# A gated-attention and pooling trunk on one core: the output product in seven-product form, joined with the mixing product into one stage of 48 steps

## The chip, the cores and the metric

One core of a Trainium2 chip runs one launch of the kernel. The metric is the device time of that launch in microseconds. TensorE (PE) does the matmuls, VectorE (DVE), ScalarE (ACT) and GpSimd (POOL) work element by element, and SyncE (SP) issues nearly all transfers (DMA). Engines run their own instruction streams in order and meet at semaphores.

## The reference

The input x is 2048 tokens by 1024 channels, all data fp32. Two layers, each followed by a layer norm of `sqrt(2)*x + y`:

```python
# layer 0: chunked gated linear attention (4 heads), silu gate, output projection
# layer 1: pooling mixer
h = x @ w_in                                  # 1024 -> 2 * 2048
u, z = split(h, [2048])
p = causal_mean(u, windows 2, 4, 8, 16 in four groups of 512 channels) - u
m = (einsum('btgc,gcd->btgd', p, w_grp) + b_grp) * scale
y = (m * silu(z)) @ w_out                     # 2048 -> 1024: the output product
x = layernorm(sqrt(2) * x + y)
```

## The kernel before, in words

Five stages follow each other: `prepare`, `project`, `attend_and_norm`, `pool_mix`, `pool_out_and_norm`.

`prepare` multiplies the group matrix into the first half of pool_w_in and stores the result (`w_fused`) in DRAM. Pooling runs over tokens and can be done after that product, so `pool_mix` computes u' and z as one product of the layer input and then pools u'.

Every fp32 product is made of rounded parts: an operand is split into `hi` (an fp32r copy, ACT) and `lo` (the rest, DVE), and `split_product` (lines 188 to 192) adds three fp32r matmuls, hi\*hi, hi\*lo and lo\*hi. A matmul has a 128x128 stationary operand and 512 moving columns.

`pool_mix` computes a 2x2 block product with seven products in place of eight (Strassen's scheme in Winograd's form). Its blocks: the weights' u and z rows by halves of K = 1024, and two halves of 512 tokens by halves of K. A step i handles one tile m of 128 output channels for half of the tokens: 32 steps are 2 halves of 16 tiles. A step has seven products in the order `ORDER`, each 4 (K tiles) times 3 matmuls, so 84. The moving operands (`x_hi[j]`, `x_lo[j]`, seven blocks of 128x2048) stay for the 16 steps of a half. The stationary ones are made for each step: POOL forms four sums (`weight_sums`), ACT rounds (`hi_part`), DVE subtracts (`lo_part`). The last product of step i frees its buffer for step i+1. DVE also joins products from PSUM with copies that ACT made (`from_p1`), and pools, shifts and gates the tile of the step before (`window`, `centre`, `shift`, `gate`).

At step 16 (`SWITCH`) the second half's moving operands come in from DRAM (`x_terms`) through a ring of four 512 KB buffers; ACT, DVE and POOL turn them into hi and lo (`next_part`, `next_lo`) as the last step of the first half lets go of each.

`pool_out_and_norm` computes the output product as plain split products: 8 blocks of 256 tokens, 16 K tiles, 2 by 2 outputs, 3 matmuls each, so 1536 matmuls. All of pool_w_out is split once in the first block and stays in SBUF; each block's mixed columns are loaded (`m_raw`), rounded and used. It starts after the last mixing step. Residual and layer norm of a block run during the next one.

In `project`, the value product comes first: two halves of 16 token tiles. The first half's raw weights are loaded and split at the start, those of the second when the last tile of the first lets go of them. SP issues these loads in the loop `for n in range(p.V_PREFETCHED, HALVES * KT)`; DVE passes `n == KT` between the two halves (lines 729 to 735). SP has nothing else to do between the two, nor has POOL.

Of the kernel before, what the change touches and what calls it, by code (L numbers as in the profile page):

```python
# [47 lines left out]
class Program:  # L48
# [6 lines left out]
    OUT_PREFETCHED = 4  # L55
    M_RAW, M_PREFETCHED = 4, 4
    QKV_LOADS = 5
    BT = 2 * P

    def __init__(self, nc, ctx, a):  # L60
# [11 lines left out]
        self.x_terms = scratch("x_terms", [PRODUCTS, P, KT // 2, BLK])  # L72

# [42 lines left out]
        self.at = self.rows_at  # L116
        self.out_raw = [self.place(f"out_raw{s}", [P, D]) for s in range(self.ROWS)]
        self.out_raw_loaded = sems("out_raw_loaded", self.ROWS)
# [5 lines left out]
        self.at = self.mix_raw_at  # L124
        self.m_raw = [self.place(f"m_raw{s}", [P, self.BT]) for s in range(self.M_RAW)]
        self.m_loaded = sems("m_loaded", self.M_RAW)
# [24 lines left out]
    def load_pair(self, sp, raw, i):  # L151

        m, s = i % MT, i % 2
# [10 lines left out]
    def prefetch_mix(self, sp):  # L164

        self.load_pair(sp, self.pair_raw0, 0)
        for n in range(self.ROWS_PREFETCHED):
            self.load_rows(sp, n, n // 2 + n % 2 * 4)

    def load_m(self, sp, b, k):  # L170

        sp.dma_start(self.m_raw[k % self.M_RAW][:], self.mixed[k, :, ds(b * self.BT, self.BT)]
                     ).then_inc(self.m_loaded[k % self.M_RAW], DMA)

    def load_out(self, sp, k):

        w_src = self.a["pool_w_out"][0].rearrange("(k p) c -> p k c", p=P)
        sp.dma_start(self.out_raw[k % self.ROWS][:], w_src[:, k, :]).then_inc(self.out_raw_loaded[k % self.ROWS], DMA)

    def prefetch_out(self, sp):  # L180

        for k in range(self.OUT_PREFETCHED):
            self.load_out(sp, k)
        for k in range(self.M_PREFETCHED):
            self.load_m(sp, 0, k)
# [235 lines left out]
def project(nc, p, a):  # L421
# [37 lines left out]
    assert p.at <= p.v_raw_at  # L459
    p.at = sums_at  # L460
# [7 lines left out]
    rank_loaded, gk_loaded = sem("rank_loaded"), sem("gk_loaded")  # L468
    (zeroed, rank_hi, rank_lo, rank_mm, rank_ready, hi, lo, gk_mm, scanned, ln_done, chain,
# [18 lines left out]
    with phase, nc.Block() as block:  # L488

        @block.sync  # L490
        def _(sp):
# [56 lines left out]

            for n in range(p.V_PREFETCHED, HALVES * KT):
# [700 lines left out]
def pool_mix(nc, p, a):  # L1250
# [58 lines left out]
    def group(i):  # L1309
        return i % MT // GT  # L1310
# [793 lines left out]
```

## Time and profile before

| | us |
|---|---|
| time before, median of 3 runs (2060.13 to 2060.49) | 2060.15 |
| the profiled execution's own time | 2062.33 |
| its span in the profile | 2060.6 |
| matmuls of `pool_mix` begin | 1042.0 |
| matmuls of `pool_out_and_norm` begin | 1698.9 |
| TensorE busy over the span | 1958.3 |

The profile is of one execution. Matmuls overlap in the pipeline, so the duration of one (about 390 ns) is longer than the distance between two; the distances are read from start times. The granted clock (PEclk) is the share of full speed, and its two levels are 1.2 and 2.4 GHz.

### The profile page before, as it was taken

Reading aid. Unit: us, or ns where it says so; the run is one execution under the profiler, and the core shown is the slowest. Engines: PE = TensorE matmul, PEld = TensorE weight load, DVE = VectorE, ACT = ScalarE, POOL = GpSimd, SP = SyncE. Lnnn points to the kernel's source line nnn. Section 1 sums busy time; section 2 is a strip of 40 time slices with the busy share of each in tenths; the row PEclk is TensorE's granted clock in tenths of the full one; section 3 lists DMA queues with packets and bytes.
Section 4 is the critical chain, followed back from the end, with each engine's and each line's share of the span. In section 5 each row is a group of like instructions: output and inputs, shape, how many; then the busy total and the mean of one; then the engine's idle time right before and its main releaser. Section 6 shows DMA issues by size and latency. Waiting matters only on the chain. (4 is left out here: it accounts for less than half of the span.)

```text
span 2060.6 us, 25436 instructions
## 1 busy us (share of the span) xinstructions
PE 1958.3 (95%) x9188; PEld 1634.2 (79%) x9188; DVE 1136.8 (55%) x1632; ACT 648.8 (31%) x1037; POOL 248.1 (12%) x183
## 2 busy tenths in 40 slices
PE   8999999999999899999679999969999979999997
PEld 7778887888888788888568888848888868888886
DVE  4330104241423577787666778897778875443345
ACT  4431113132232443333533333343333324111111
POOL 0000000000000000000243453353322300000000
PEclk9999999999999999999889999989999989999999
DMA  7751211423323844543414444242222226323222
GB/s 257 214 174 47 94 56 41 114 77 104 91 76 88 295 156 168 177 162 128 163 52 153 136 154 151 72 153 78 80 89 92 72 85 228 106 88 100 87 87 87
DMA packets 220861, 248.80 MB, mean 121 GB/s; under 512 B 18416, under 2 KB 172400, under 8 KB 220784
## 3 DMA queue, kind: packets, MB, share of 16 engines
q1 hardware_dynamic: 216176, 239.40, 36.3%
q10 hardware_dynamic: 4608, 8.39, 1.1%
q8 instruction: 45, 0.74, 0.2%
q14 instruction: 32, 0.26, 0.0%
HBM read 164.91 MB, written 82.84 MB: 120 GB/s over the span
## 5 line engine op out<-in xcount | busy, mean ns | idle before, releaser
L190 PE MATMUL banks<-m_x_hi,m_w_hi 128*128 128x512 f32 x896 | 352.9, 394 | 33.6 <-DVE m_x_lo L1692 14.7
L191 PE MATMUL banks<-m_x_lo,m_w_hi 128*128 128x512 f32 x896 | 351.6, 392 | 0.0
L192 PE MATMUL banks<-m_x_hi,m_w_lo 128*128 128x512 f32 x896 | 351.4, 392 | 0.0
L190 PEld LDWEIGHTS banks<-m_x_hi,m_w_hi 128*128 128x128 f32 x896 | 170.1, 190 | 70.4 <-issue 35.0
L190 PE MATMUL banks<-o_w_hi,o_m_hi 128*128 128x512 f32 x512 | 200.2, 391 | 13.2 <-DVE o_w_lo L2057 13.2
L190 PE MATMUL banks<-x_hi,h_w_hi 128*128 128x512 f32 x512 | 199.9, 390 | 0.8 <-DVE h_g_out L810 0.8
L191 PE MATMUL banks<-o_w_lo,o_m_hi 128*128 128x512 f32 x512 | 199.9, 390 | 0.0
L192 PE MATMUL banks<-o_w_hi,o_m_lo 128*128 128x512 f32 x512 | 199.7, 390 | 0.0
L192 PE MATMUL banks<-x_hi,h_w_lo 128*128 128x512 f32 x512 | 199.3, 389 | 0.0
L191 PE MATMUL banks<-x_lo,h_w_hi 128*128 128x512 f32 x512 | 199.2, 389 | 0.0
L192 PEld LDWEIGHTS banks<-m_x_hi,m_w_lo 128*128 128x128 f32 x896 | 170.0, 190 | 36.0
L191 PEld LDWEIGHTS banks<-m_x_lo,m_w_hi 128*128 128x128 f32 x896 | 170.1, 190 | 35.0
L1608 POOL TENSOR_TENSOR m_s<-pair_raw 128x512 f32<-128x512 f32 x16 | 20.5, 1280 | 1119.6 <-POOLq L924 1007.0
L1527 ACT ACTIVATE m_w_hi<-m_s 128x512 fp32r<-128x512 f32 x128 | 80.6, 633 | 235.4 <-PE banks L192 233.6
L2051 DVE TENSOR_TENSOR o_m_lo<-m_raw,o_m_hi 128x256 fp32r<-128x256 f32 x128 | 52.4, 423 | 179.2 <-ACT o_m_hi L1997 179.2
L1997 ACT ACTIVATE o_m_hi<-m_raw 128x256 fp32r<-128x256 f32 x128 | 53.3, 416 | 247.7 <-PE banks L192 238.9
L190 PEld LDWEIGHTS banks<-o_w_hi,o_m_hi 128*128 128x128 f32 x512 | 96.6, 189 | 34.2 <-issue 14.0
L190 PEld LDWEIGHTS banks<-x_hi,h_w_hi 128*128 128x128 f32 x512 | 96.1, 188 | 22.1 <-DVE h_g_out L810 2.1
L191 PEld LDWEIGHTS banks<-o_w_lo,o_m_hi 128*128 128x128 f32 x512 | 96.5, 189 | 20.1
L192 PEld LDWEIGHTS banks<-o_w_hi,o_m_lo 128*128 128x128 f32 x512 | 96.5, 189 | 20.0
L192 PEld LDWEIGHTS banks<-x_hi,h_w_lo 128*128 128x128 f32 x512 | 96.1, 188 | 20.0
L191 PEld LDWEIGHTS banks<-x_lo,h_w_hi 128*128 128x128 f32 x512 | 96.1, 188 | 19.7
(220 smaller groups left out, 3533.8 us busy)
## 6 DMA issues: line engine op xcount, KB each, us to landing
m_raw<-mixed SPq DMA_DIRECT2D x128, 128.0 KB, 2.6
p_in<-in_pool_w_in SPq DMA_DIRECT2D x32, 256.0 KB, 4.8
p_rows<-in_x SPq DMA_DIRECT2D x16, 512.0 KB, 5.4
w_fused<-p_out SPq DMA_DIRECT2D x32, 256.0 KB, 4.0
v_tiles<-v_out ACTq DMA_DIRECT2D x32, 256.0 KB, 2.1
h_raw<-in_gla_w_in SPq DMA_DIRECT2D x16, 512.0 KB, 4.1
g_tiles<-h_g_out SPq DMA_DIRECT2D x32, 256.0 KB, 2.3
k<-k_tiles SPq DMA_DIRECT2D x32, 256.0 KB, 4.3
```

The lines of the kernel that those rows point to most:

```text
L190: nc.tensor.matmul(out, a_hi, b_hi, start=first, stop=False, skip_group_check=True)
L191: nc.tensor.matmul(out, a_hi, b_lo, start=False, stop=False, skip_group_check=True)
L192: return nc.tensor.matmul(out, a_lo, b_hi, start=False, stop=last, skip_group_check=True)
L1527: nc.scalar.activation(w_hi[j][:], weights(i, j), ACT.Copy).then_inc(w_hi_done, 1)
L1608: nc.gpsimd.tensor_tensor(s1[:], r[:, KT:KT + HALF_K, :], r[:, KT + HALF_K:2 * KT, :], ALU.add).then_inc(w_summed, 1)
L1997: nc.scalar.activation(m_hi[k % SLOTS][:], m_raw[k % SLOTS][:], ACT.Copy).then_inc(hi, 1)
L2051: nc.vector.tensor_tensor(m_lo[k % SLOTS][:], m_raw[k % SLOTS][:], m_hi[k % SLOTS][:].bitcast(F32), ALU.subtract).then_inc(lo, 1)
```

## The change

`pool_mix` and `pool_out_and_norm` become one stage, `pool_mix_and_out`, of 48 steps with one loop body. Steps 0 to 31 mix as before. Steps 32 to 47 compute the output product in the same seven-product form: a step takes 256 tokens (two blocks of 128, stationary) by the 1024 output columns (two blocks of 512, moving), over half of K = 2048. Steps 32 to 39 take the mixed channels 1024 to 2047 and store the partial result with the residual to DRAM (`partial`); steps 40 to 47 take channels 0 to 1023, add the partial result, and normalise. Moving operands change three times, at steps 16, 32 and 40. The four blocks of them that are sums of pool_w_out blocks are computed on POOL in `project` and go to DRAM (`w_terms`).

At each change of operands, products 0 and 1 of the new set are loaded ahead; each other block is loaded into the place of its own `x_lo` (`x_raw`) once its product in the last step is done, and turned at fixed slots of the program (`HI_TURNED`, `LO_TURNED`). Products 4 and 5 of the first step after a change multiply the raw fp32 operands directly, one fp32 matmul in place of three fp32r ones (`NATIVE`). Two neighbouring steps (15 and 16) take the same tile, so that no new weights are made there, and the order of tiles is a list (`TILES`). The first product is copied by ACT from one PSUM bank to another, where PE adds the second product onto it, in place of DVE additions; a product's ORDER is changed for that, and two small matmuls without use are put ahead of steps 0 and 1.

```diff
+        self.w_terms = scratch("w_terms", [2, P, 4, KT // 2, BLK])
+        self.partial = scratch("partial", [SEQ, D])
@@ project, SyncE
+            def load_out_rows(c):
+                if c >= 2:
+                    sp.wait_ge(out_summed, 4 * (c - 1))
...
+                for r in range(2):
+                    k = first + r * HALF_K
+                    sp.dma_start(out_rows[c % 2][:, r, :], a["pool_w_out"][0][k * P:(k + 1) * P, :]
+                                 ).then_inc(out_rows_loaded[c % 2], DMA)
+            def store_out_terms(c):
+                sp.wait_ge(out_summed, 4 * (c + 1))
+                sp.dma_start(p.w_terms[c // HALF_K, :, :, c % HALF_K, :], out_terms[:]).then_inc(out_stored, DMA)
             for n in range(p.V_PREFETCHED, HALVES * KT):
+                if n == KT + p.V_RAW:
+                    load_out_rows(0)
+                    for c in range(2 * HALF_K):
+                        if c + 1 < 2 * HALF_K:
+                            load_out_rows(c + 1)
+                        store_out_terms(c)
@@ project, GpSimd
+            for c in range(2 * HALF_K):
+                pool.wait_ge(out_rows_loaded[c % 2], (c // 2 + 1) * 2 * DMA)
+                if c:
+                    pool.wait_ge(out_stored, c * DMA)
+                nc.gpsimd.tensor_tensor(t1, b12, b11, ALU.subtract).then_inc(out_summed, 1)
+                nc.gpsimd.tensor_tensor(t3, b22, b12, ALU.subtract).then_inc(out_summed, 1)
...
+                nc.gpsimd.tensor_tensor(t2, b22, t1, ALU.subtract).then_inc(out_summed, 1)
...
+                nc.gpsimd.tensor_tensor(t4, b21, t2, ALU.subtract).then_inc(out_summed, 1)
@@ project, VectorE
                 if n == KT:
...
+                    dve.wait_ge(out_stored, 2 * HALF_K * DMA)
                     nc.vector.memset(rank_w[:].bitcast(F32), 0.0).then_inc(zeroed, 1)
@@ pool_mix_and_out
+    MIX, OUT = 2 * MT, NT
+    STEPS = MIX + OUT
+    SECOND = MIX + OUT // 2
+    LAST_OF_EPOCH = (MT - 1, MIX - 1, SECOND - 1)
+    ORDER = (1, 5, 6, 2, 7, 3, 4)
+    NATIVE = (4, 5)
+    HI_TURNED, LO_TURNED = ({0: (0, 0), 1: (0, 1), 2: (0, 4), 3: (1, -1), 6: (1, 3), 4: (1, 4), 5: (1, 5)},
+                            {0: (0, 0), 1: (0, 1), 2: (0, 4), 3: (1, -1), 6: (1, 3), 4: (1, 4), 5: (2, -1)})
+    TILES = tuple(range(GT, MT)) + (1, 2, 3, 0) + (0,) + tuple(range(KT, MT)) + tuple(range(GT, KT)) + (1, 2, 3)
@@ SyncE
             for i in range(STEPS):
+                s, o, c = set_of(i), i - 1, i - FIRST_CHUNK
+                if follows(o):
+                    sp.wait_ge(product_mm, 7 * o + PRODUCTS)
+                    load_x(epoch(i), PRODUCTS - 1)
+                if i != MT and s + 2 < SETS:
+                    for n in (0, 3, 6):
+                        sp.wait_ge(w_lo_done, parts_to(s, n))
...
+                    load_pair(s + 2)
...
+                if i == MIX:
+                    load_res(MIX)
+                elif i > MIX + 1 and i + 1 < STEPS:
+                    load_res(i + 1)
+                if follows(i):
+                    for n in range(PRELOADED, 5):
+                        sp.wait_ge(product_mm, 7 * i + n + 1)
+                        load_x(epoch(i) + 1, n)
+                if 0 <= o < MIX:
+                    store_mixed(o)
@@ TensorE
+                    pe.wait_ge(*((u2_copied, i + 1) if i < MIX else added(i, 2)))     # product 4 (j == 7)
+                    pe.wait_ge(*((u3_added, i + 1) if i < MIX else added(i, 4)))      # product 6 (j == 4)
...
+                    if native(i, n):
+                        last = nc.tensor.matmul(bank(i, j), weights(set_of(i), j)[:, k, :], x_raw[j][:, k, :],
+                                                start=opens and k == 0, stop=k == HALF_K - 1, skip_group_check=True)
+                    else:
+                        last = split_product(nc, bank(i, j), w_hi[j][:, k, :], w_lo[j][:, k, :], x_hi[j][:, k, :],
+                                             x_lo[j][:, k, :], opens and k == 0, k == HALF_K - 1)
@@ ScalarE
+                if 0 <= o < MIX:
+                    act.wait_ge(product_mm, 7 * o + PRODUCTS)
+                    nc.scalar.activation(z[o % 2][:, N1], bank(o, 4), ACT.Silu).then_inc(silu_n1, 1)
+                    if o == MIX - 1:
+                        nc.scalar.preload_act_table_set("natural_log_exp_and_others")
...
+                nc.scalar.activation(bank(i, 6), bank(i, 1), ACT.Copy).then_inc(seeded, 1)
+                next_hi(i, 0)
+                for turn in turning(HI_TURNED, i, 0):
+                    turn_hi(*turn)
@@ VectorE, output steps: one of these after each product, next_lo (lo_part of the next set) between them
+                if o >= MIX:
+                    add(o, 4, 1, N1, True)
...
+                if o >= SECOND:
+                    norm_moments(o, 0)
+                    norm_moments(o, 1)
...
+                if not mixes:
+                    add(i, 5, 1, N2, True)
...
+                if follow:
...
+                    centre(o)
+                if o >= SECOND:
+                    norm_end(o, 0)
+                if not mixes:
+                    add(i, 6, 0, N2, True)
...
+                if follow:
+                    shift(o)
...
+                    gate(o)
+                for turn in turning(LO_TURNED, i, 3):
+                    turn_lo(*turn)
+                if o >= SECOND:
+                    norm_end(o, 1)
+                if mixes:
+                    add_u3(i)
+                else:
+                    add(i, 7, 1, N2, False)
```

## Rows read from the trace of the kernel before

**Rows 1.** Windows: busy us (x) of each engine, PEclk, DMA share, GB/s.

```profile
1339.00:1393.00 54.00, 35.04 (x130) 27.62 (x129) 50.06 (x40) 23.17 (x30) 28.73 (x13) 0.81 0.45 146
1393.00:1686.00 293.00, 293.00 (x1294) 242.40 (x1292) 225.25 (x278) 98.89 (x164) 77.33 (x55) 1.00 0.23 78
...
1699.00:2051.00 352.00, 350.39 (x1536) 289.32 (x1536) 157.24 (x292) 74.49 (x186) 0.00 (x0) 0.99 0.34 112
```

**Rows 2.** PE's timeline: start us, duration us, instruction, idle time before it.

```profile
1347.78 0.47 PE L190 MATMUL banks<-m_x_hi,m_w_hi 128*128 128x512 f32 x1 [2.03 <-DVE m_u L1766]
1358.83 0.77 PE L190 MATMUL banks<-m_x_hi,m_w_hi 128*128 128x512 f32 x1 [5.36 <-DVE m_z L1821]
1359.39 0.63 PE L191 MATMUL banks<-m_x_lo,m_w_hi 128*128 128x512 f32 x1
1359.82 0.63 PE L192 MATMUL banks<-m_x_hi,m_w_lo 128*128 128x512 f32 x1
...
1387.06 0.77 PE L190 MATMUL banks<-m_x_hi,m_w_hi 128*128 128x512 f32 x1 [11.57 <-DVE m_u L1766]
...
1698.90 0.79 PE L190 MATMUL banks<-o_w_hi,o_m_hi 128*128 128x512 f32 x1 [12.73 <-DVE o_w_lo L2057]
```

**Rows 3.** PE's timeline in a mixing step, the 1st and 28th of 28 matmuls.

```profile
1337.66 0.39 PE L191 MATMUL banks<-m_x_lo,m_w_hi 128*128 128x512 f32 x1
...
1343.78 0.39 PE L191 MATMUL banks<-m_x_lo,m_w_hi 128*128 128x512 f32 x1
```

**Rows 4.** PE's timeline in attention: fp32 matmuls, two records each.

```profile
850.17 0.39 PE L1013 MATMUL banks<-q,k 128*128 128x64 f32 x2
850.39 0.39 PE L1011 MATMUL banks<-q,k 128*128 128x64 f32 x2
...
858.74 1.05 PE L1029 MATMUL banks<-a_scores,v 128*128 128x128 f32 x8
859.63 1.06 PE L1034 MATMUL banks<-q,a_state 128*128 128x128 f32 x8
```

**Rows 5.** POOL's timeline: its sums in a mixing step.

```profile
1505.53 1.28 POOL L1608 TENSOR_TENSOR m_s<-pair_raw 128x512 f32<-128x512 f32 x1 [9.65 <-DVE m_w_lo L1707]
...
1508.81 1.80 POOL L1614 TENSOR_TENSOR m_s<-pair_raw 128x512 f32<-128x512 f32 x1 [0.63 <-DVE m_w_lo L1707]
```

**Rows 6.** DVE's groups, 1393 to 1680 us: busy us, mean ns, idle before.

```profile
L1707 DVE TENSOR_TENSOR m_w_lo<-m_s,m_w_hi 128x512 fp32r<-128x512 f32 x58 | 40.8, 704 | 9.8 <-ACT m_w_hi L1527 9.5
...
L1730 DVE TENSOR_TENSOR m_win_a<-m_h 128x1039 f32<-128x1039 f32 x15 | 18.6, 1242 | 3.0 <-DVE m_h L1774 3.0
L1760 DVE TENSOR_TENSOR m_win_a<-m_z,m_win_b 128x1024 f32<-128x1024 f32 x8 | 17.6, 2203 | 0.3
```

**Rows 7.** DVE's groups, 1699 to 2051 us.

```profile
L2023 DVE SCALAR_TENSOR_TENSOR o_res<-o_x,banks 128x512 f32<-128x512 f32 x31 | 19.4, 681 | 3.9 <-PE banks L192 3.9
...
L2044 DVE TENSOR_TENSOR o_res<-o_res,o_ln_g 128x1024 f32<-128x1024 f32 x15 | 18.4, 1226 | 0.5
```

**Rows 8.** ACT's group, 1042 to 1690 us, that turns moving operands.

```profile
L1536 ACT ACTIVATE m_x_hi<-m_ring 128x1024 fp32r<-128x1024 f32 x14 | 14.6, 1057 | 12.1 <-DMA m_ring<-x_terms 11.7
```

**Rows 9.** DMA issues of the whole run: count, KB each, us from issue to landing.

```profile
pair_raw<-in_pool_w_in SPq DMA_DIRECT2D x16, 512.0 KB, 5.0
...
mixed<-m_win_b SPq DMA_DIRECT2D x16, 512.0 KB, 2.6
```

**Rows 10.** Value product, before its second half: DVE's timeline.

```profile
143.17 0.91 DVE L732 MEMSET h_rank_w<- 128x1024 f32 x1 [0.16 <-issue]
222.63 2.50 DVE L734 TENSOR_TENSOR v_lo<-v_raw,v_hi 128x512 fp32r<-128x512 f32 x4 [78.55 <-ACT v_hi L647]
```

**Rows 11.** The same: ACT's timeline.

```profile
220.90 0.60 ACT L661 ACTIVATE v_out<-banks 128x512 f32<-128x512 f32 x1 [4.84 <-PE banks L192]
```

**Rows 12.** The end: DVE's timeline of the last block.

```profile
2050.64 1.28 DVE L2023 SCALAR_TENSOR_TENSOR o_res<-o_x,banks 128x512 f32<-128x512 f32 x2
...
2056.26 1.22 DVE L2046 TENSOR_TENSOR o_res<-o_res,o_ln_b 128x1024 f32<-128x1024 f32 x1
```

More of the change, by code:

```diff
@@ new lines, in pool_mix_and_out, with set_of, first_step, follows @@
+    x_loaded = [sem(f"x_loaded{n}") for n in range(PRODUCTS)]
+    res_loaded, out_stored = ([sem(f"{n}{s}") for s in range(3)] for n in ("res_loaded", "out_stored"))
+    def set_of(i):
+        return i if i < MT else i - 1
+    def first_step(s):
+        return s if s < MT else s + 1
+    SETS = set_of(STEPS - 1) + 1
+    def follows(i):
+        return i in LAST_OF_EPOCH
+    def native(i, n):
+        return n in NATIVE and i - 1 in LAST_OF_EPOCH
+    def parted(s, n):
+        return not native(first_step(s), n)
@@ L1309, in group, with parts_to, turns_to, turning @@
+    def parts_to(s, n):
+        return sum(parted(c, o) for c in range(s + 1) for o in range(PRODUCTS) if (c, o) <= (s, n))
+    def turns_to(e, n):
+        return PRODUCTS * (e - 1) + TURNS.index(n) + 1
+    def turning(turned, i, slot):
+        return [(epoch(i - later) + 1, n) for n, (later, at) in turned.items() if at == slot and follows(i - later)]
+    def epoch(i):
+        return sum(i > last for last in LAST_OF_EPOCH)
     def group(i):
-        return i % MT // GT
+        return TILES[i] // GT
@@ new lines, in _ @@
+                next_hi(i, 4)
+                if mixes:
+                    act.wait_ge(u3_added, i + 1)
+                    nc.scalar.activation(z[i % 2][:, N2], z[i % 2][:, N2], ACT.Silu).then_inc(silu_n2, 1)
+                for turn in turning(HI_TURNED, i, 4):
+                    turn_hi(*turn)
+                next_hi(i, 5)
+                for turn in turning(HI_TURNED, i, 5):
+                    turn_hi(*turn)
+            for b in range(2):
+                norm_rstd(STEPS - 1, b)
@@ new lines, in _ @@
+                for turn in turning(LO_TURNED, i, 3):
+                    turn_lo(*turn)
+                if o >= SECOND:
+                    norm_end(o, 1)
+                if mixes:
+                    add_u3(i)
+                else:
+                    add(i, 7, 1, N2, False)
+                next_lo(i, 4)
+                for turn in turning(LO_TURNED, i, 4):
+                    turn_lo(*turn)
+                if mixes:
+                    add_c12(i)
+                else:
+                    add(i, 3, 0, N2, False)
```

827 lines of the change are left out of this document (357 added, 470 removed).

## Prediction

> **What bounds the kernel now.** I read the windows by stage first, then TensorE's waits in order of time, then the groups of each other engine. In the mixing stage TensorE is busy all the time apart from 1339 to 1393 us, and in the output stage it is busy for 350 of 352 us [rows 1]. So the end is set by how many matmuls TensorE has and by a few places where it stands. The distance of two matmuls of 512 columns is (1343.78 - 1337.66) / 27 = 0.2267 us [rows 3], so a step of 84 matmuls takes 19.04 us. Other engines matter only where TensorE has to wait for them, and there are four such places behind 1042 us. Three of them are in the change of moving operands at step 16: 2.0, 5.4 and 11.6 us. The fourth is in front of the output stage, 12.7 us [rows 2]. In that fourth one DVE pools and gates the last tile and then turns the first operands of the next stage, with nothing for TensorE to do.
>
> A long wait costs twice. Behind 5.4 us of standing the matmuls come 0.43 us apart (1359.39 to 1359.82), behind 2.0 us they don't [rows 2, 3]: the granted clock, 0.81 in that window [rows 1], has gone from its 2.4 GHz level to 1.2 GHz for a while.
>
> **Matmuls.** The output product had 1536 split matmuls and gets 16 x 84 = 1344. 192 fewer at 0.2267: -43.5 us. All of these stand on the path that sets the end.
>
> **Native fp32 products.** 3 changes x 2 products x 4 K tiles = 24 fp32 matmuls of 512 columns replace 72 split ones (16.3 us). No such matmul is in the trace. The nearest are fp32 with 128 columns: 8 records, which are four matmuls, take 859.63 - 858.74 = 0.89 us, so 0.22 us each; one of 64 columns takes 850.39 - 850.17 = 0.22 us as well [rows 4]. Equal prices at 64 and 128 columns say that at these widths the two weight loads of each can be what counts. The lower bound is then two ordinary passes, 0.453 us, 10.9 us in all (-5.4). The upper one is the price of 128 columns scaled by four, 0.89 us, 21.4 us in all (+5.1). I take +5.1, as 0.22 us is four times the 53 ns that 128 columns would take at 2.4 columns per ns, and the wider row is the nearer one. The Trainium skill ("FP8 and Floating Point Precision", TensorE Precision Notes) says that true fp32 goes through the array in four passes. By that rule the sum would stand at +5.4, and this edit alone is a loss that only a shorter wait can pay.
>
> The two matmuls without use cost 0.43 (the first is at the low clock) + 0.23: +0.7 us.
>
> **The change at step 16.** What goes: the window 1339 to 1393 holds 130 matmuls, 29.5 us worth, so 24.5 us were lost to standing and the low clock [rows 1]. -24.5 us. What comes: I walk the new order with time from the start of the last step of a set. A product ends every 2.72 us. Turning one block of 2048 elements takes ACT 1.9 us (1.06 for 1024 and 0.63 for 512 in this stage, extended [rows 8]) and DVE 2.4 us (twice 1.24 less the overlap, plus contention [rows 6]). Products 0 and 1 are loaded ahead and turned by about 9 and 12 us. Products 2 and 3 are let go at 8.2 and 10.9, land 4 to 5 us later and are turned at about 19 and 24; they are wanted at 24.5 and 27.2. Products 4 and 5 need no turning, only the load. Product 6 is let go at 19.0 and loaded by 24, but ACT and DVE come to it only at their slot after product 3, at 33, and DVE has then done `gate` first and does `add_u3` after it: 37. TensorE wants both at 19.0 + 16.3 + 1.7 (longer native products) = 37. I take +0.3, bounds 0 and 6. DVE is light there: a tile of the first group, no new weights in step 15. If it weren't, product 6 is late first, then the sums of the next step.
>
> **From mixing to output, step 32.** What goes: 12.7 us of standing, and in the output stage 352 - 1536 x 0.2267 = 3.8 us, of which I count 3.5 as gone (low clock, second wait; the rest is the end of the last matmul) [rows 1, 2]: -16.2 us. What comes: DVE finishes the last tile inside step 32, covered by product matmuls. But `load_res(32)` stands in SP's queue behind `load_x` of product 6, and behind `load_pair` (1 MB), which waits until the last `lo` of the set is made. On ACT a Silu and a table load come before that part, so about 3.3 us into the step; the residual's 1 MB is issued at 4.1. 512 KB land in 2.6 to 3.6 us, the second half of a pair in 5.0 [rows 9], so 2 MB in one queue need 7 to 8 us: it lands at 11 to 12. DVE stands at `add(32, 5)`, with `next_lo`, `centre` and `add(32, 6)` queued behind it, and these are done at 14.4. TensorE wants `add(32, 6)` for product 4 at 10.9: 3.5 us. `gate`, `turn_lo` and `add(32, 7)` then come at about 22, 0.6 us late for product 6. With a share for the clock, which fell behind 5.4 us and not behind 2.0: +5.5 us, bounds 0 (residual landed by 5.4) and 10.
>
> **Step 40** has the same turning and a residual that is loaded a step earlier: 0, bounds 0 and 5.
>
> **DVE inside steps.** In steps 41 to 47 DVE has seven `lo_part` (0.70 alone, 0.62 back to back: 4.6 us), six additions (0.68: 4.1), two layer norms (four stats of about 0.65, aggregates, four passes of 1024 at 1.24: 8.0) [rows 6, 7], with gaps 17.0 of 19.04 us. Walked in order, `add(i, 6)` is 0.8 us ahead of TensorE and `add(i, 7)` 0.7. In mixing steps of the fourth group it is 4.6 + 4 x 1.24 + 1.24 + 0.8 + 1.3 to 2.2 + 1.4, about 15 us, and `add_u3` has about 0.5 us to spare. These covers are thin: +2 us for all, bounds 0 and 11.
>
> **The value product.** POOL's sums go into an interval when SP and POOL have nothing to do: from 143.2 to DVE's next subtraction at 222.6 [rows 10]. But DVE's memset now waits for the last store, the eight rounds are a chain (one buffer of sums, each round waits for the store of the one before), and DVE's `v_lo` of the second half stands behind the memset. The chain: first rows 4.9 us, 8 x four sums at 1.34 (1.28 and a start [rows 5]) = 42.9, 8 stores of 1 MB. A 512 KB store takes 2.6 [rows 9], 1 MB between 3.9 and 5.2; I take 4.2, and 0.1 to notice: 34.4. Together 82.2, so 225.4; after the memset (0.9 [rows 10]) `v_lo` starts at 226.3 and ends at 227.0. TensorE is ready at 220.9 + 5.44 = 226.3 [rows 11] and so stands 0.7 us, then 1.7 more, since the next raw block is loaded only when the first two are split. +2.4 us, bounds 0 (3.9) and 13.5 (5.2, with clock loss).
>
> **The end.** After the last matmul there were 10.0 us [rows 12]. The new order does one addition, the passes of one half, the stats and passes of the other: 7.4, and a store of 3.1: +0.5 us.
>
> **Sum.** -43.5 + 5.1 + 0.7 - 24.5 + 0.3 - 16.2 + 5.5 + 0 + 2 + 2.4 + 0.5 = -67.7 us. The profiled execution took 2062.33 (span 2060.6), which gives 1994.6; the median of the runs is 2.2 us lower, and so 1992.5.
>
> **Rivals.**
> *Native products are cheap* (two passes): 10.4 us less, 1982. The equal prices at 64 and 128 columns speak for it, the clean 53 ns x 4 against. 0.10.
> *The chain of output sums is long*: stores of 1 MB share their queue with 1 MB loads and take 5.3 to 7.4 us. 8 x 1.1 to 3.2 more, 2003 to 2018. The first of two loads lands unhindered today, which speaks against. 0.15.
> *Operand changes stall as today*: loads of 1 MB every 2.7 us (up to 390 GB/s) arrive late and each change costs 7 us more, about 2012. The change of today moved 146 GB/s over its 54 us [rows 1], but no row shows such a demand met or missed. 0.12.
> *GpSimd and DVE block each other*: `gate` takes 2203 ns in mixing, and a pass of its shape 1226 without POOL; POOL's third sum takes 1.80 beside it and 1.28 alone [rows 5, 6, 7]. If all 5.1 us of POOL's sums came on top of DVE, the last seven steps would be 22.1 us (+21), eight fourth-group steps 20 (+6), and the changes +10: about 2030. Against it: other DVE groups of the stage are near their lone times. The Trainium skill ("SBUF — State Buffer", Who interferes with whom) says that a DVE instruction with two SBUF inputs contends with a GpSimd one that reads SBUF, and the later one is blocked. By that rule alone it would be this rival; the rows show only one pair that pays. 0.08.
> *The other side, slower*: DVE is the bound in all 48 steps. It decides from 67.7 / 48 = 1.4 us per step, when DVE's walk takes 20.5 us instead of 15 to 17. The window at 1339 shows what that looks like (DVE 50 of 54 us). 0.03.
> The forecast itself: 0.52.
>
> **Numbers.** 1992.5 us. Range 1980 to 2016: from cheap native products, with no stall at all but the taken ones, to the long chain and slow changes; it leaves out the blocking rival and the slower one, and the far ends of the others. The change is faster unless 67 us are lost again; 0.2% (4.1 us) is what a measurement can tell from no change. Faster 0.95, same 0.01, slower 0.04.
>
> **What the new profile would show.** Matmul groups of 512 columns with 192 + 72 fewer, plus 48 records of fp32 with 512 columns whose distance prices the native product (0.45 or 0.22). PE's waits: none above 1 us at steps 16 and 40, 3 to 4 us at step 32 behind `add` on `m_res`, released by a DMA; `v_lo` starting near 226. Mixing and output steps 19.04 us apart. DVE idle of about 2 us in each of the last steps. The prediction is wrong if steps are longer than 19.1 us, if a change has a wait over 5 us, or if `v_lo` starts after 232.

## The result, and the profile after

The kernel after takes 2048.09 us (median of 4 runs, 2046.28 to 2050.58), the one before 2060.32 beside it: a ratio of 0.9939, interval 0.9924 to 0.9955. So it is faster, by 0.6% where 3.3% was forecast, and 2048.1 lies far outside the range of 1980 to 2016. The profiled execution's span is 2045.8 us, against 2060.6 before: -14.8 us where the sum said -67.7.

The change removed the matmuls that it was to remove, so 53 us are lost somewhere else. The groups on the page of the kernel after name the engine that TensorE waits for:

```profile
L165 PE MATMUL banks<-m_x_hi,m_w_hi 128*128 128x512 f32 x1320 | 520.5, 394 | 29.4 <-DVE m_z L1995 18.2
...
L165 PE MATMUL banks<-v_hi,x_hi 128*128 128x512 f32 x256 | 102.0, 398 | 16.9 <-DVE v_lo L754 16.9
```

Two lines, two places: 29.4 us in front of the steps' products, 18.2 of them behind `add_u3` (L1995), and 16.9 us in the value product. The windows of the kernel after say where in the 48 steps:

```profile
1102.00:1320.00 218.00, 204.26 (x906) 166.95 (x905) 161.96 (x171) 81.93 (x146) 102.96 (x72) 0.98 0.42 135
...
1440.00:1686.00 246.00, 246.00 (x1087) 203.71 (x1086) 170.41 (x206) 96.19 (x167) 82.97 (x52) 1.00 0.27 92
1686.00:1755.00 69.00, 62.70 (x250) 47.17 (x249) 52.47 (x49) 30.13 (x36) 22.60 (x12) 0.95 0.57 200
1755.00:1850.00 95.00, 95.00 (x421) 78.67 (x420) 44.85 (x65) 24.36 (x41) 25.79 (x20) 1.00 0.53 188
1850.00:1919.00 69.00, 60.83 (x246) 46.95 (x245) 54.88 (x61) 26.98 (x34) 22.43 (x12) 0.95 0.63 229
1919.00:2019.00 100.00, 97.19 (x420) 77.79 (x419) 84.96 (x124) 28.07 (x60) 24.34 (x16) 1.00 0.40 147
```

The columns are those of [rows 1]. Outside the changes of operands TensorE is full, mixing and output alike; 352 us of output [rows 1], 22.0 us for a sixteenth of them, have become steps of 19.04. Behind 1042 us, what is lost is lost in 1102 to 1320, at the changes, and a little in each of the last steps.

For a finer ruler I take ScalarE's copy of the first product from bank to bank (L1773), which comes once a step. These are steps 0, 2, 11, 16, 18, 31, 34, 39, 42 and 47 of the kernel after, from ScalarE's timeline:

```profile
1063.99 0.58 ACT L1773 ACTIVATE banks<-banks 128x512 f32<-128x512 f32 x1 [4.45 <-PE banks L167]
...
1102.21 0.58 ACT L1773 ACTIVATE banks<-banks 128x512 f32<-128x512 f32 x1 [1.60 <-PE banks L167]
...
1300.97 0.58 ACT L1773 ACTIVATE banks<-banks 128x512 f32<-128x512 f32 x1 [1.84 <-PE banks L167]
...
1396.17 0.58 ACT L1773 ACTIVATE banks<-banks 128x512 f32<-128x512 f32 x1 [0.32 <-PE banks L167]
...
1438.77 0.58 ACT L1773 ACTIVATE banks<-banks 128x512 f32<-128x512 f32 x1 [1.60 <-PE banks L167]
...
1686.29 0.58 ACT L1773 ACTIVATE banks<-banks 128x512 f32<-128x512 f32 x1 [1.60 <-PE banks L167]
...
1754.51 0.58 ACT L1773 ACTIVATE banks<-banks 128x512 f32<-128x512 f32 x1 [2.03 <-PE banks L167]
...
1849.71 0.58 ACT L1773 ACTIVATE banks<-banks 128x512 f32<-128x512 f32 x1 [2.03 <-PE banks L167]
...
1918.64 0.58 ACT L1773 ACTIVATE banks<-banks 128x512 f32<-128x512 f32 x1 [2.03 <-PE banks L167]
...
2019.06 0.58 ACT L1773 ACTIVATE banks<-banks 128x512 f32<-128x512 f32 x1 [2.03 <-PE banks L167]
```

Over 84 matmuls at 0.2267, that is 19.04 us a step, the stretches cost:

| stretch | measured | steps x 19.04 | over | of it forecast |
|---|---|---|---|---|
| 2 to 11 | 198.76 | 171.4 | 27.4 | the transposes, as before |
| 16 to 18 | 42.60 | 38.1 | 4.5 | 2.0 (0.3 and two native products) |
| 31 to 34 | 68.22 | 57.1 | 11.1 | 7.2 |
| 39 to 42 | 68.93 | 57.1 | 11.8 | 1.7 |
| 42 to 47 | 100.42 | 95.2 | 5.2 | below 2 |

The intervals are steady between those stretches: 19.04 in each of them. Only the stretches as a whole are TensorE's time. Inside one the copy itself can be late, as at step 32, where ScalarE does another block and a table load ahead of it.

Not all of the loss is standing. Between steps 2 and 11 TensorE's waits are 13.7 of the 19.7 us over the kernel before, and most of the rest comes behind the last two waits, of 2.60 and 4.45 us, where the granted clock is 0.83 and 0.71 over the next 10 us. Between 31 and 34 the waits are 6.3 us (1.65, 4.41 and 0.24) and the fp32 products 1.4; the other 3.4 fit the clock, which is 0.50 in the 5 us behind the longer wait. Between 39 and 42 they are 8.2 us (1.27 and 6.89), with 0.67 behind the longer one.

**The value product.** Timelines of GpSimd, VectorE and TensorE of the kernel after:

```profile
151.97 1.28 POOL L632 TENSOR_TENSOR h_out_terms<-h_out_rows 128x512 f32<-128x512 f32 x1 [149.27 <-DMA h_out_rows<-in_pool_w_out]
...
163.77 1.29 POOL L632 TENSOR_TENSOR h_out_terms<-h_out_rows 128x512 f32<-128x512 f32 x1 [6.66 <-DMA w_terms<-h_out_terms]
...
174.81 1.29 POOL L632 TENSOR_TENSOR h_out_terms<-h_out_rows 128x512 f32<-128x512 f32 x1 [5.87 <-DMA w_terms<-h_out_terms]
...
228.60 1.26 POOL L632 TENSOR_TENSOR h_out_terms<-h_out_rows 128x512 f32<-128x512 f32 x1 [4.58 <-DMA w_terms<-h_out_terms]
...
238.44 0.91 DVE L752 MEMSET h_rank_w<- 128x1024 f32 x1 [93.88 <-DMA w_terms<-h_out_terms]
239.27 2.43 DVE L754 TENSOR_TENSOR v_lo<-v_raw,v_hi 128x512 fp32r<-128x512 f32 x4
...
239.95 0.80 PE L165 MATMUL banks<-v_hi,x_hi 128*128 128x512 f32 x1 [12.27 <-DVE v_lo L754]
```

A round is some 11.0 us: four sums in 5.1 to 5.2, then 5.8 to 6.7 of waiting for the round's store. The DMA part of the page gives 5.7 us from issue to landing for these eight stores. Only the last wait, when no load shares the queue any more, is 4.6. So `v_lo` comes at 239.3 and not at 226.3, and TensorE stands for 12.3 us. In the 10 us behind that wait the granted clock is 0.82.

**Steps 2 to 11.** GpSimd, ScalarE, VectorE and TensorE in step 10, the kernel after:

```profile
1272.93 1.30 POOL L1868 TENSOR_TENSOR m_stage_t<-m_stage_b,m_stage_a 128x256 f32<-128x256 f32 x1 [11.77 <-ACT m_stage_b L1735]
...
1277.15 1.61 POOL L1873 TENSOR_TENSOR m_stage_t<-m_stage_a,m_stage_t 128x256 f32<-128x256 f32 x1
1278.73 1.28 POOL L1851 TENSOR_TENSOR m_s<-m_pair_raw 128x512 f32<-128x512 f32 x1
...
1280.04 0.63 ACT L1713 ACTIVATE m_w_hi<-m_s 128x512 fp32r<-128x512 f32 x1 [2.22 <-POOL m_s L1851]
...
1280.71 1.22 DVE L1919 TENSOR_TENSOR m_w_lo<-m_s,m_w_hi 128x512 fp32r<-128x512 f32 x1 [2.54 <-ACT m_w_hi L1713]
...
1292.52 0.77 PE L165 MATMUL banks<-m_x_hi,m_w_hi 128*128 128x512 f32 x1 [4.45 <-DVE m_z L1995]
```

Read it from the top. GpSimd has been idle for 11.8 us, since it waits for the transposed chunk (`stage_terms`, L1868). Only behind its four sums (5.8 us) does it make the first weight sum, L1851. ScalarE waits for that sum, VectorE waits 2.54 us for ScalarE, and everything queued on VectorE, `centre`, `gate` and at last `add_u3`, is late. Before, `weight_sums` stood ahead of `stage_terms` in GpSimd's loop; the diff swaps the two calls.

### The profile page after: what moved, and what is told of

Same layout as the page of the kernel before. It is cut to its first block, busy times and chain, and to the rows that moved or that the text cites. A ratio compares the mean times of both kernels' runs of the same rounds, so it can differ in the third digit from the quotient of the medians.

```text
span 2045.8 us, 24456 instructions
## 1 busy us (share of the span) xinstructions
PE 1929.6 (94%) x8974; PEld 1595.9 (78%) x8974; DVE 1157.4 (57%) x1539; ACT 700.2 (34%) x1065; POOL 393.2 (19%) x268
## 4 chain that ended last, share of the span: by engine, by line
PE 33%; DVE 7%; issue 5%; POOL 3%; ACT 2%; DVEq 0%; ACTq 0%; POOLq 0%
PE banks L165 11%; PE banks L167 11%; PE banks L166 11%; DVE m_w_lo L1919 2%; DVE m_x_lo L1933 1%; ACT m_w_hi L1713 1%; POOL m_stage_t L1869 1%; DVE m_win_b L1965 1%; POOL m_stage_t L1868 1%; POOL m_s L1851 1%; ACT m_x_hi L1725 0%; POOL m_stage_t L1871 0%; DVE m_win_a L1965 0%; DVE m_res L2016 0%; DVE m_x_lo L1911 0%
## 5 line engine op out<-in xcount | busy, mean ns | idle before, releaser
L165 PE MATMUL banks<-m_x_hi,m_w_hi 128*128 128x512 f32 x1320 | 520.5, 394 | 29.4 <-DVE m_z L1995 18.2
L166 PE MATMUL banks<-m_x_lo,m_w_hi 128*128 128x512 f32 x1320 | 516.6, 391 | 0.0
L167 PE MATMUL banks<-m_x_hi,m_w_lo 128*128 128x512 f32 x1320 | 516.3, 391 | 0.0
L1851 POOL TENSOR_TENSOR m_s<-pair_raw 128x512 f32<-128x512 f32 x24 | 44.1, 1840 | 912.4 <-POOLq L944 792.9
L1919 DVE TENSOR_TENSOR m_w_lo<-m_s,m_w_hi 128x512 fp32r<-128x512 f32 x184 | 142.8, 777 | 61.0 <-ACT m_w_hi L1713 59.4
L165 PE MATMUL banks<-v_hi,x_hi 128*128 128x512 f32 x256 | 102.0, 398 | 16.9 <-DVE v_lo L754 16.9
L167 PEld LDWEIGHTS banks<-x_hi,h_w_lo 128*128 128x128 f32 x512 | 96.1, 188 | 20.1
L165 PE MATMUL banks<-a_w_hi,a_o_hi 128*128 128x512 f32 x256 | 101.5, 396 | 2.3 <-DVE a_res L1190 1.7
L166 PE MATMUL banks<-v_lo,x_hi 128*128 128x512 f32 x256 | 101.3, 396 | 0.0
L167 PE MATMUL banks<-v_hi,x_lo 128*128 128x512 f32 x256 | 101.3, 396 | 0.0
L166 PE MATMUL banks<-a_w_lo,a_o_hi 128*128 128x512 f32 x256 | 100.1, 391 | 0.0
L167 PE MATMUL banks<-a_w_hi,a_o_lo 128*128 128x512 f32 x256 | 100.0, 391 | 0.0
```

The costliest lines, as they stand in the source:

```text
L165: nc.tensor.matmul(out, a_hi, b_hi, start=first, stop=False, skip_group_check=True)
L166: nc.tensor.matmul(out, a_hi, b_lo, start=False, stop=False, skip_group_check=True)
L167: return nc.tensor.matmul(out, a_lo, b_hi, start=False, stop=last, skip_group_check=True)
L1851: nc.gpsimd.tensor_tensor(s1[:], a21, a22, ALU.add).then_inc(w_summed, 1)
L1919: nc.vector.tensor_tensor(w_lo[j][:], weights(s, j), w_hi[j][:].bitcast(F32), ALU.subtract).then_inc(w_lo_done, 1)
```

## The experiments

The first four each undo or cut one thing in the kernel after.

**The order of two calls on GpSimd.**

```diff
-                if 0 <= i - FIRST_CHUNK - 1 < CHUNKS:
-                    stage_terms(i - FIRST_CHUNK - 1)
                 if i + 1 < STEPS and set_of(i + 1) != set_of(i):
                     weight_sums(set_of(i + 1))
+                if 0 <= i - FIRST_CHUNK - 1 < CHUNKS:
+                    stage_terms(i - FIRST_CHUNK - 1)
```

> Only the order of two calls in POOL's loop changes: the weight sums of the next set stand ahead of the copies and subtractions of the next chunk's values (stage_terms), as they did in the kernel before. Theory (queue order): in steps 2 to 10 of mixing the first sum is late behind stage_terms, ScalarE and VectorE wait 2.5 us each for it, and TensorE waits 18.2 us in all for L1995. With the order undone these waits are gone, the steps that transpose values take 19.95 us again as in the kernel before, and the span falls from 2045.8 to about 2027 (-16 to -20). Rival (VectorE has too much to do in these steps, or a load is late): the intervals of 20.7 to 26.5 us stay, and the span moves by less than 5 us.

Measured: span 2025.6, time 2029.46 (ratio 0.9847, 0.9818 to 0.9875). Steps 2 and 11 from ScalarE's timeline of this kernel:

```profile
1100.19 0.58 ACT L1773 ACTIVATE banks<-banks 128x512 f32<-128x512 f32 x1 [1.60 <-PE banks L167]
...
1279.26 0.58 ACT L1773 ACTIVATE banks<-banks 128x512 f32<-128x512 f32 x1 [1.60 <-PE banks L167]
```

179.07 us instead of 198.76: -19.7, the queue theory's size. The steps that transpose take 19.95 us, as in the kernel before. VectorE had enough room in them; it only got its work late. The whole span is 20.2 us shorter; the other stretches moved by up to 2.0 us, some up and some down.

**One store for each sum of a round.**

```diff
-                sp.wait_ge(out_summed, 4 * (c + 1))
-                sp.dma_start(p.w_terms[c // HALF_K, :, :, c % HALF_K, :], out_terms[:]).then_inc(out_stored, DMA)
+                for o, n in enumerate((0, 2, 1, 3)):
+                    sp.wait_ge(out_summed, 4 * c + o + 1)
+                    sp.dma_start(p.w_terms[c // HALF_K, :, n, c % HALF_K, :], out_terms[:, n, :]
+                                 ).then_inc(out_stored[n], DMA)
...
+                    pool.wait_ge(out_stored[0], c * DMA)
                 nc.gpsimd.tensor_tensor(t1, b12, b11, ALU.subtract).then_inc(out_summed, 1)
```

> The store of a round's four sums of the output weights (1 MB, one DMA) becomes four stores of 256 KB, each issued as its sum is ready, and each sum waits only for the store of its own buffer. Theory (one chain per round: 5.4 us of sums, then a store of 5.7 us that the next round waits for): a round takes 5.5 to 7 us instead of 11.0, the value product's first v_lo is no longer held until 239.3 but comes at 222 to 226, and the mixing matmuls start at 1043 to 1047 instead of 1058.8: -12 to -16 us. Rival (the stores share the DMA engines with the loads, and what a store needs, not the chain, sets the round): rounds stay over 10 us, and the span moves by less than 3.

Measured: span 2027.4, time 2031.8 (0.9858, 0.9824 to 0.9892). GpSimd's and VectorE's timelines of this kernel:

```profile
196.78 1.29 POOL L635 TENSOR_TENSOR h_out_terms<-h_out_rows 128x512 f32<-128x512 f32 x1 [1.97 <-DMA w_terms<-h_out_terms]
...
204.57 0.91 DVE L763 MEMSET h_rank_w<- 128x1024 f32 x1 [62.88 <-DMA w_terms<-h_out_terms]
220.66 2.50 DVE L765 TENSOR_TENSOR v_lo<-v_raw,v_hi 128x512 fp32r<-128x512 f32 x4 [15.17 <-ACT v_hi L676]
```

The last round begins at 196.8 instead of 228.6, the memset has 15 us to spare, and `v_lo` waits for ScalarE's `v_hi`, as it did before the change [rows 10]. From the value product's first matmul to mixing's first it is 1040.36 - 133.77 = 906.6 us, against 1058.80 - 136.34 = 922.5 in the kernel after and 1041.99 - 135.26 = 906.7 before. The whole loss of 15.7 us was the chain; the same sums cost nothing when a sum waits only for its own buffer. The value product's first matmul lies at 132.5 to 136.3 us in the executions profiled here, also where the code up to there is the same, which is why I compare distances.

**The residual's load ahead of the pair at step 32.**

```diff
+                if i == MIX:
+                    load_res(MIX)
                 if i != MT and s + 2 < SETS:
```

> At step 32 the load of the residual x tiles is issued ahead of the weight pairs of the next set instead of behind them. Theory (late load): the TensorE wait of 4.41 us at 1719.8 for L2013, behind VectorE's 3.28 us for the load, is gone, and the steps 31 to 33 shrink by 4 to 5 us; the span falls by that. Rival (VectorE's turning of the product's operands is just behind the load and takes its place): less than 1.5 us.

The kernel after, at step 32 (SyncE, VectorE, TensorE):

```profile
1707.93 0.92 SPq L1453 DMA_DIRECT2D m_pair_raw<-mixed  x2
1708.96 0.45 SPq L1514 DMA_DIRECT2D m_res<-x  x1
...
1716.62 0.69 DVE L2013 SCALAR_TENSOR_TENSOR m_res<-m_res,banks 128x512 f32<-128x512 f32 x1 [3.28 <-DMA m_res<-x]
...
1719.79 8.38 PE L1665 MATMUL banks<-m_x_raw,m_s 128*128 128x512 f32 x13 [4.41 <-DVE m_res L2013]
```

Measured with the load first: 64.13 us from step 31 to step 34 instead of 68.22, so -4.1; VectorE waits 1.14 us and TensorE 2.26 in place of 4.41, with 0.83 more in step 33. So the wait did not go, it was halved, and the rest of the 4.1 us fits the clock: behind the shorter wait it stays at 1.00. The span is 2039.2 and the time 2042.48 (0.9910, 0.9881 to 0.9938). The other 2.5 us of the span are not this edit's: 5.2 were gained ahead of mixing, 1.6 lost at step 17 and 1.0 at step 41. The late load is worth the 4 us expected, and 7.0 us over 57.1 remain at this change, 1.4 of them native products.

**Weight sums cut to a quarter.** `s1` to `s4` are made for one K tile of four behind the first set; the rest is left out, so the output is not the reference's.

> GpSimd's sums of the weight quarters are cut to one K tile of four for every set after the first, so that the second half of the mixing and the whole output product use sums that are partly left out (the output is not the reference's). Theory (GpSimd and VectorE stretch each other when both run, beside the lateness of the first sum): the output steps 43 to 47 fall from 20.13 to 19.04-19.3 us, the stall of step 41 (8.8 us) falls below 4, and steps 5 to 10 lose most of their excess; the span falls by 15 to 25 us. Rival (VectorE's own work is too long for a step even when alone): the last steps stay at 20.1 and step 41 stays over 7; only steps 5 to 10 shrink, and not by more than in the run that reorders the queue.

Measured: span 2008.7, time 2011.25 (0.9758, 0.9730 to 0.9786). Steps 2 to 9 take 19.95 us each. Steps 16 to 18 take 39.52 us instead of 42.60: TensorE's wait of 2.81 us in step 17 is gone. Steps 39 to 42 take 62.50 us instead of 68.93; VectorE's blocks of 2048 elements take 2.28 to 2.31 us each there. In the kernel after these are the rows of that place:

```profile
1881.94 2.46 POOL L1856 TENSOR_TENSOR m_s<-pair_raw 128x512 f32<-128x512 f32 x1 [20.47 <-PE banks L1665]
...
1884.44 0.63 ACT L1713 ACTIVATE m_w_hi<-m_s 128x512 fp32r<-128x512 f32 x1 [3.49 <-POOL m_s L1856]
...
1886.91 1.29 POOL L1851 TENSOR_TENSOR m_s<-m_pair_raw 128x512 f32<-128x512 f32 x1
1886.91 3.44 DVE L1933 TENSOR_TENSOR m_x_lo<-m_x_raw,m_x_hi 128x2048 fp32r<-128x2048 f32 x1 [1.12 <-ACT m_x_hi L1725]
...
1888.28 3.23 POOL L1854 TENSOR_TENSOR m_s<-m_s,m_pair_raw 128x512 f32<-128x512 f32 x1
...
1893.69 3.38 DVE L1933 TENSOR_TENSOR m_x_lo<-m_x_raw,m_x_hi 128x2048 fp32r<-128x2048 f32 x1
...
1902.89 2.17 DVE L2036 SCALAR_TENSOR_TENSOR m_res<-m_res,m_rstd,m_ln_b 128x1024 f32<-128x1024 f32 x1
1904.98 0.68 DVE L2016 TENSOR_TENSOR m_res<-m_res,banks 128x512 f32<-128x512 f32 x1
...
1905.80 0.76 PE L165 MATMUL banks<-m_x_hi,m_w_hi 128*128 128x512 f32 x1 [6.89 <-DVE m_res L2016]
```

But the last five steps went from 20.13 to no better than 19.87, so GpSimd is worth a quarter of a microsecond of their 1.09. The rest stays with the sums cut. That it is too much work for VectorE, as the rival says, does not follow yet; the last run below tests it. At step 32, where the residual is late in this kernel too, 67.44 us are hardly less than 68.22.

**The three edits together,** to see whether the gains add, and as a base for what follows.

> The three edits together: weight sums ahead of the copied chunks' sums on GpSimd, four stores of 256 KB in a round of the output weights' sums, the residual load ahead of the pair at step 32. Theory (three separate stalls): 18.2 us from the steps 3 to 10, 15.7 to 16.4 us from the value product, 2.5 to 4 us at step 32 add up; the span is 2007 to 2010 and the time 2009 to 2013, 2.3 to 2.5% under the kernel before. Rival (a stall that goes lets another one in): over 2015.

Measured: span 2003.3, time 2008.41 (2005.68 to 2010.61; ratio 0.9750, 0.9734 to 0.9767). Steps 31 to 34 take 62.88 here. The stretches add up: -19.7 between steps 2 and 11, -15.7 up to mixing, -5.3 at step 32, 40.7 in all, where the time fell by 39.7 us from 2048.09. The span is 3.7 us under the forecast, the time 0.6.

**The norm's ends at the end of a step.** Both calls of `norm_end(o, ...)` move behind `add(i, 3, ...)`.

> Beside the three edits, VectorE's ends of the layer norm of the step before (two instructions of 128x1024 for each of two row tiles) stand at the end of an output step, behind the add of product 3, instead of ahead of the adds of products 6 and 7. Theory (VectorE's order, not the sum of its work, makes TensorE wait for the add behind a norm's end): the steps 43 to 47 fall from 20.13 to 19.04-19.3 (5 us in all) and the stall of step 41 (9 to 10 us) shrinks by 3.5 to 7; 8 to 12 us less than with the three edits alone. Rival (the work itself is too much): steps 43 to 47 stay over 19.8 and the total moves by under 3 us.

Measured: span 2003.2, time 2004.32 (0.9727, 0.9708 to 0.9747). Step 41 shrank from 28.67 to 24.22 and the last five steps from 20.1 to 19.64. So the order does matter: it gave 6.7 us of steps (4.5 and 2.2). Of these, 4.3 went again at the end, 31.1 us from step 47's copy against 26.8 with the three edits, and 2.1 lie in places that the edit does not touch (1.6 at step 17, 0.5 ahead of mixing), so the spans are the same. The medians differ by 4.1 us. I had expected 8 to 12 and had not thought of the end, where the late norm of the block before is in front of the last block's.

**No fp32 products.**

```diff
-    NATIVE = (4, 5)
+    NATIVE = ()
...
-    HI_TURNED, LO_TURNED = ({0: (0, 0), 1: (0, 1), 2: (0, 4), 3: (1, -1), 6: (1, 3), 4: (1, 4), 5: (1, 5)},
-                            {0: (0, 0), 1: (0, 1), 2: (0, 4), 3: (1, -1), 6: (1, 3), 4: (1, 4), 5: (2, -1)})
+    HI_TURNED, LO_TURNED = ({0: (0, 0), 1: (0, 1), 2: (0, 4), 3: (1, -1), 4: (1, 0), 5: (1, 1), 6: (1, 3)},
+                            {0: (0, 0), 1: (0, 1), 2: (0, 4), 3: (1, -1), 4: (1, 0), 5: (1, 1), 6: (1, 3)})
```

> Beside the three edits, no product is computed in fp32: the fifth and sixth products of a change are turned into two parts in the step behind it, between its first three products. Theory (forecast: the two fp32 products spare VectorE and ScalarE work in an overfull stretch): the 1.42 us that each pair of fp32 products costs TensorE goes at three changes (-4.3), but the turning stands in the way of adds and parts, and each change loses 2 to 8 us; the sum is 2 to 18 us above the kernel with the three edits. Rival (the fp32 products hold GpSimd's third and fourth sum, 20 to 40 us of waits each time, and with them ScalarE's parts for 3.5 to 6.6 us): without them each change is cheaper, and the sum falls by 5 us or more.

Measured: span 2004.0, time 2005.85. Steps 39 and 42 with the three edits, then the same two steps without fp32 products:

```profile
1806.37 0.58 ACT L1784 ACTIVATE banks<-banks 128x512 f32<-128x512 f32 x1 [2.03 <-PE banks L167]
...
1876.12 0.58 ACT L1784 ACTIVATE banks<-banks 128x512 f32<-128x512 f32 x1 [2.03 <-PE banks L167]
```

```profile
1815.18 0.58 ACT L1784 ACTIVATE banks<-banks 128x512 f32<-128x512 f32 x1 [2.03 <-PE banks L167]
...
1876.86 0.58 ACT L1784 ACTIVATE banks<-banks 128x512 f32<-128x512 f32 x1 [2.03 <-PE banks L167]
```

| change at | three edits | no fp32 products | difference |
|---|---|---|---|
| 16 (steps 16 to 18) | 42.62 | 45.94 | +3.3 |
| 32 (31 to 34) | 62.88 | 68.62 | +5.7 |
| 40 (39 to 42) | 69.75 | 61.68 | -8.1 |

Neither theory holds for all three. The fp32 products pay at the first two changes, as the first theory says, and cost 8 us at the third. What is different there can be read from `LO_TURNED`: product 5's operand can't be overwritten before its fp32 product is done, so its `lo` comes at the head of the second step after the change. At step 41 that is the first step with norm work (the 3.38 us row at 1893.69 above); at 17 and 33 there is none. That this late `lo` is the cause is argued and not shown alone: without fp32 products GpSimd's third sum is not held either. But that sum is held at step 16 too, for 40.3 us, in the kernel after, and there the fp32 products pay.

**fp32 products at two changes of three,** then the norm's ends on top of it in two orders.

> Beside the three edits, fp32 products at the changes of steps 16 and 32 only; at step 40 the fifth and sixth product's operands are turned between the first three products of step 40, as in the run without fp32 products. Theory (without fp32 products the changes at 16, 32 and 40 moved by +3.3, +5.7 and -8.1 us, so they are worth it at two changes and not at the third, where the last turning then falls into the first step with norm work): the span falls by 7.5 to 8.5 us from the kernel with three edits, to 1995-1996, and the changes at 16 and 32 stay as with the three edits. Rival (the gain at step 40 hung on the earlier changes): under 3 us.

> The kernel with fp32 products at two changes, and the ends of the norm at the end of a step. With the norm's ends moved the last steps took 19.63 instead of 20.13, and that with fp32 products at the last change; theory: steps 41 to 47 lose 0.5 us each, 3 to 3.5 us in all. Rival (the move helped only by what it took from the stall of step 41): under 1 us.

> As the kernel before in this list, but the norm's first end stands behind the add of product 7 and only the second behind that of product 3. Theory (TensorE's 0.34 us waits come from two norm ends, 6 us, that stand together ahead of the next step's adds): the last steps take 19.04 to 19.3 us, 2.5 to 4 us less than with both at the end. Rival (VectorE is the bound of these steps: 83.7 us busy in 100 with a stretched sum beside GpSimd's): no change or up to 1 us.

| | span | median us | ratio, interval | steps 39 to 42 | 42 to 47 | step 47 to the end |
|---|---|---|---|---|---|---|
| three edits | 2003.3 | 2008.41 | 0.9750, 0.9734 to 0.9767 | 69.75 | 100.42 | 26.8 |
| + fp32 at two changes | 1996.3 | 2000.02 | 0.9711, 0.9695 to 0.9727 | 61.76 | 100.35 | 26.8 |
| + norm ends last | 1997.5 | 2000.30 | 0.9711, 0.9695 to 0.9728 | 60.63 | 98.25 | 31.1 |
| + norm ends apart | 1995.4 | 1997.41 | 0.9694, 0.9678 to 0.9710 | 60.64 | 95.20 | 28.9 |

The first gave the forecast 8 us at step 40; its span fell by 7.0, since step 17 is 1.6 us longer in this execution. The second had shorter steps as expected and a later end, so nothing remained. In the third the last five steps are at TensorE's own pace at last, from ScalarE's timeline (steps 42 and 47):

```profile
1871.27 0.58 ACT L1786 ACTIVATE banks<-banks 128x512 f32<-128x512 f32 x1 [2.03 <-PE banks L167]
...
1966.47 0.58 ACT L1786 ACTIVATE banks<-banks 128x512 f32<-128x512 f32 x1 [2.03 <-PE banks L167]
```

95.20 / 5 = 19.04, with VectorE's work unchanged: it was never the bound of these steps. Its order was: two norm ends that stand in front of adds which TensorE wants. Of the 6.3 us of steps that this order saves against fp32 at two changes alone (1.1 and 5.2), 2.1 go at the end and 2.9 went at step 32 in this execution, where TensorE waited 2.81 us behind VectorE's wait for the residual instead of 1.04. That the medians differ by 2.6 us is at the edge of what these runs can tell.

## Why the prediction was wrong

Where the 53 us went, by the prediction's own steps:

| step of the prediction | forecast | measured | missed |
|---|---|---|---|
| DVE inside steps, mixing (GpSimd's order not read) | below 2 | +19.7 | 19.7 |
| the value product | +2.4 | +15.7 | 13.3 |
| step 40 | 0 | +10.4 | 10.4 |
| step 32 | +5.5 | +9.7 | 4.2 |
| last steps | within 2 | +5.2 | 3.2 |
| the change at 16 | +0.3 | +3.1 | 2.8 |
| the first 136 us | 0 | +1.1 | 1.1 |

Measured is over 19.04 a step, less 1.42 for each change's fp32 products, which were priced apart; in the first row it is over the 19.95 that the steps with transposes took before, and in the second over the distance before. The 2 us forecast for all steps are counted once, in the last steps. Together 54.7; the other terms came out 1.8 us better than forecast.

**What held.** The matmuls: output steps take 19.04, where TensorE does not wait. The fp32 products, a price that no row of before had: 16 records in one row of TensorE's timeline of the kernel after.

```profile
1404.13 7.03 PE L1665 MATMUL banks<-m_x_raw,m_s 128*128 128x512 f32 x16
```

7.03 / 8 = 0.88 us per matmul by duration, 0.86 by the step that is 20.48 instead of 19.04 long (1870.30 to 1890.78). The forecast was 0.89 from the records of 128 columns [rows 4], with 0.45 as the other end; the cheap rival is dead. The Trainium skill's four passes ("FP8 and Floating Point Precision", TensorE Precision Notes) give an estimate of 4 x 0.2267 = 0.907, and the trace nearly agrees, at 3.8 to 3.9 passes. The end, nearly: 10.85 us from the last matmul's start, where the same distance was 11.13 before. The 10.0 us of the forecast began at VectorE's addition [rows 12] and not at the matmul, so +0.5 was forecast and -0.3 came.

**"DVE inside steps", the largest miss.** The walk counted VectorE's work and gave it 0.5 us to spare at `add_u3`. It took for granted that the first weight sum is there when wanted. I had not read that GpSimd's two calls change places. The failed step is the list of what moves: a swap of two calls whose work stays the same has no cost of its own and so no line in a sum; its price is what waits behind it. The run that swaps them back shows all 19.7 us, of which 13.7 are waits of TensorE.

**The value product.** The mechanism was right, down to which instruction waits and that `v_lo` follows. The size of one term was off: a 1 MB store was taken at 4.2 us plus 0.1, from stores of 512 KB that ran without loads beside them [rows 9]. Here two loads of 512 KB are issued right behind each store, in its queue, and the wait behind the sums is 5.8 to 6.7; without such loads it is 4.6. Eight rounds multiply that. The 15.7 us are over my own bound of 13.5, and the rival "long chain", with 5.3 to 7.4 us a store, had the true price; I gave it 0.15, with the reason that the first of two loads lands unhindered, which says nothing about a store with two loads beside it. (Its lower end of 2003 is 2 us too high: 8 x 1.1 over 1992.5 is 2001.)

**Step 40, forecast at 0.** I took it for step 16 with lighter cover. Three things meet there, and no term had them: GpSimd's third sum waits 20.5 us for an fp32 product to release its operand, so ScalarE waits 3.5 us for it; VectorE and GpSimd stretch each other; and product 5's late `lo` falls into the first norm. Sums cut to a quarter leave 5.4 of 11.8 us over 57.1; no fp32 products, beside the three edits, leave 4.6 of 12.6. How the rest divides between the three was not separated further.

**Step 32.** The chain of the forecast (pair, residual, `add(32, 5)`, `add(32, 6)`) is what the rows show, 4.4 us of TensorE's wait against 3.5 forecast. In front of it `add_u3` of step 31 is late behind a `centre` of 2.32 us, which is 1.22 when GpSimd is quiet, and TensorE stands 1.65 us more. Of the 4.2 us missed, 1.65 are this wait, 0.9 the longer one at `add(32, 6)` and 2.0 the clock, for which the forecast had about 1.4 us where 3.4 fit it; the last 0.6 us of the forecast came as 0.24.

**The change at 16.** The walk ended with step 16 and called VectorE light. TensorE's wait, 2.81 us for `add_u3`, comes in step 17: VectorE turns product 5's operand at its head (3.38 us instead of 2.29, beside GpSimd) and then has its usual work. With the sums cut to a quarter the wait is gone and 1.44 us over 38.1 remain, the price of the fp32 products. So GpSimd's sums make all of this miss, by stretching VectorE or by coming late (the third was held for 40.3 us); which of the two was not separated.

**The last steps.** The walk put `add(i, 6)` and `add(i, 7)` 0.8 and 0.7 us ahead of TensorE; in the kernel after TensorE waits 0.56 us in each of these steps for an add (L2016). The last run shows that no work had to go, only the two norm ends from in front of these adds.

**Engines that block each other.** This was a rival with 0.08 for its full size. It is neither absent nor the main cause: VectorE's block of 2048 elements takes 2.29 us alone, and 3.44 and 3.38 beside a sum of GpSimd, which then takes 3.23 instead of 1.29. Cut sums brought about 6.4 us at step 40, 3.1 at step 16 and under 1.1 in the last five steps together, and what they brought in steps 2 to 10 the order alone brings too. The Trainium skill ("SBUF — State Buffer", Who interferes with whom) says that the later of the two is blocked. The trace agrees: at 1886.91 GpSimd's sum takes its usual 1.29 us and VectorE's block, begun with it, 1.15 more than alone; GpSimd's next sum, begun while that block runs, takes 1.94 more, as if it had started at 1890.2, when the block is about done. The effect costs only where VectorE has no time to spare: in steps 22 to 25 `centre` takes 2.20 us and the steps still take 19.04.

## What to carry to other kernels

When an edit changes the order of calls on any engine, write down for each moved call who waits for its result and by when, even if no work is added; here that engine was idle for 12 us in such a step, and the swap still cost 20 in all. A chain of sum and store with one buffer pays the store's latency in every round, so give each part its own store and its own semaphore, or take the latency under the loads that will share the queue. A method that pays at one change of operands can lose at another, and late work on an engine with room to spare must still be placed apart: measure by place, with one instruction per step as a ruler, not by the sum.

## What the runs showed of the hardware

The same wait can cost twice or not at all. With the three edits and with fp32 products at two changes TensorE waits 2.81 us for the same instruction in step 17, and the code there is the same. TensorE's windows of 5 us behind that wait, the first from the kernel with the three edits (wait ended at 1395.00), the second from the one with fp32 products at two changes (1394.46):

```profile
1395.00:1400.00 5.00, 5.00 (x22) 4.13 (x23) 3.14 (x5) 2.16 (x4) 2.59 (x2) 1.00 0.26 105
```

```profile
1395.00:1400.00 5.00, 5.00 (x16) 3.94 (x15) 1.80 (x2) 1.43 (x3) 2.55 (x2) 0.66 0.16 66
```

The granted clock stayed at its 2.4 GHz level in one; in the other it fell to 1.2 GHz for part of the window, with matmuls 0.43 us apart, and the step took 23.48 instead of 21.87 us. Nine of the kernels profiled here have this wait; the step took 21.8 to 21.9 us in three of them and 23.4 to 23.5 in six. Two kernels with the same code there can so differ by 1.6 us, which is more than some of the effects sought; waits and not step lengths tell whether an edit worked.

Instructions with two operands in SBUF take longer when GpSimd and VectorE meet: up to 2.5 times on GpSimd (3.23 us for 1.29), 1.5 times for VectorE's block (3.44 for 2.29) and 1.9 times for `centre` (2.32 for 1.22). VectorE's with one operand in PSUM stayed at 0.68 in the same stretch.
